# Moving the scan products of a hybrid backbone step behind the attention step of their place

### Which function is being tuned?

```python
def hgrn2_chunked(q, k, v, logf, s0):          # mixer B, a scan over chunks
    b = jnp.cumsum(lf, axis=3)
    ...
    attn = jnp.einsum("bhntk,bhntsk,bhnsk->bhnts", q, decay, k)
    o_intra = jnp.einsum("bhnts,bhnsv->bhntv", attn, v)
    kv = jnp.einsum("bhnsk,bhnsv->nbhkv", k_dec, v)
    ...

def diff_attention(q1, q2, k1, k2, v, lam):    # mixer A; C has one softmax
    p1 = jax.nn.softmax(q1 @ k1 * scale)
    p2 = jax.nn.softmax(q2 @ k2 * scale)
    return (p1 - lam * p2) @ v

x  = x + gate1 * concat(A, B, C, D) @ w_out
h2 = RMSNorm(x) * (1 + scale2) + shift2
x  = x + gate2 * MoE(h2)
```

### What does the change do?

On TensorE, VectorE and ScalarE the work of a scan unit at a place (`kd`, `gram`, `kv`, and what copies or uses them) comes behind the attention step and the dense products of that place; before, it came ahead of them. The order of the PSUM banks follows. The dense products `cq` 1, `ck` 1, `cvdu` 1 and `ada` 2 stand at the fourth place of their unit where they stood at the third; the operands of the next unit's last levels come behind the attention step of the fourth place.

```diff
--- before.py
+++ after.py
@@ -96,9 +96,9 @@
 NUNIT = len(UNITS)
 FIRST_C = NT * H
 PER_UNIT = 4
-DENSE = {(0, 0): [("cq", 0)], (0, 2): [("cq", 1)], (1, 0): [("ck", 0)], (1, 2): [("ck", 1)], (2, 0): [("cvdu", 0)],
-         (2, 2): [("cvdu", 1)], (3, 0): [("cvdu", 2)], (2, 1): [("cc",)], (3, 1): [("bo", 0)], (3, 2): [("du",)], (3, 3): [("dy",), ("nk",)],
-         (4, 0): [("ada", 0)], (4, 1): [("ada", 1)], (4, 2): [("ada", 2)], (5, 0): [("ada", 3)], (5, 1): [("ada", 4)],
+DENSE = {(0, 0): [("cq", 0)], (0, 3): [("cq", 1)], (1, 0): [("ck", 0)], (1, 3): [("ck", 1)], (2, 0): [("cvdu", 0)],
+         (2, 3): [("cvdu", 1)], (3, 0): [("cvdu", 2)], (2, 1): [("cc",)], (3, 1): [("bo", 0)], (3, 2): [("du",)], (3, 3): [("dy",), ("nk",)],
+         (4, 0): [("ada", 0)], (4, 1): [("ada", 1)], (4, 3): [("ada", 2)], (5, 0): [("ada", 3)], (5, 1): [("ada", 4)],
          (5, 2): [("mod", 4)], (5, 3): [("ada", 5), ("bo", 1), ("bo", 2)]}
 NORM_A = FIRST_C + 4
 WO_ORDER = [0, 1, 4, 5, 6, 7, 2, 3]
@@ -144,13 +144,13 @@
     jobs += [("bq", l, 0), ("bq", l, 1)] + [("av", l, t) for t in range(NT)] + [("bvg", l, t) for t in range(NT)]
     jobs += [("aT", l, w, hp) for w in range(2) for hp in range(HP)]
     for u in range(NUNIT):
-        jobs += [("kd", l, u)]
         for g in range(PER_UNIT):
-            jobs += [("gram", l, u, h2, g // 2) for h2 in range(2)] if g in (0, 2) else []
-            jobs += [("kv", l, u)] if g == 1 else []
             jobs += attend_jobs(l, PER_UNIT * u + g)
             for what in DENSE.get((u, g), []):
                 jobs += dense_jobs(l, what)
+            jobs += [("kd", l, u)] if g == 0 else []
+            jobs += [("gram", l, u, h2, g // 2) for h2 in range(2)] if g in (0, 2) else []
+            jobs += [("kv", l, u)] if g == 1 else []
     for i in range(PER_UNIT * NUNIT, len(ATT) + 3):
         jobs += attend_jobs(l, i)
     jobs += [("gbc", l, 0, s, b) for s in range(2) for b in range(2)] + [("mT", l, c) for c in (0, 1, 4, 5)]
@@ -953,13 +953,14 @@
                 for hp in range(HP):
                     copy_out(akT[:, hp, :], ("aT", l, 1, hp), 4 * P)
                 for u in range(NUNIT):
-                    keys_out(u)
                     for g in range(PER_UNIT):
-                        if g == 1 and 2 <= u + 1 < NUNIT:
-                            decays(u + 1)
                         attend(PER_UNIT * u + g)
                         for what in DENSE.get((u, g), []):
                             dense_out(what)
+                        if g == 0:
+                            keys_out(u)
+                        if g == 1 and 2 <= u + 1 < NUNIT:
+                            decays(u + 1)
                 for i in range(PER_UNIT * NUNIT, len(ATT) + 3):
                     attend(i)
                 act.wait_ge(d_st, 16 * HP * 2 * (l + 1))
@@ -1320,20 +1321,20 @@
                 operands(l, 0, range(NLEV))
                 for u in range(NUNIT):
                     for g in range(PER_UNIT):
+                        attend(PER_UNIT * u + g)
+                        for what in DENSE.get((u, g), []):
+                            if what[0] == "mod":
+                                modulation(group(*BETWEEN[l][what[1] - 1]))
                         if g == 0:
                             placed_scores(l, u, 0)
                         if g == 1:
                             states(l, u)
                         if g == 2:
                             placed_scores(l, u, 1)
+                        if g == 2 and u + 1 < NUNIT:
+                            operands(l, u + 1, range(4))
                         if g == 3 and u + 1 < NUNIT:
                             operands(l, u + 1, range(4, NLEV))
-                        attend(PER_UNIT * u + g)
-                        if g == 2 and u + 1 < NUNIT:
-                            operands(l, u + 1, range(4))
-                        for what in DENSE.get((u, g), []):
-                            if what[0] == "mod":
-                                modulation(group(*BETWEEN[l][what[1] - 1]))
                 for i in range(PER_UNIT * NUNIT, len(ATT) + 3):
                     attend(i)
                 gate_diagonals(l, 0)
@@ -1807,15 +1808,16 @@
                     moved(pe, ("av", l, t))
                     moved(pe, ("bvg", l, t))
                 for u in range(NUNIT):
-                    decayed_keys(u)
                     for g in range(PER_UNIT):
+                        attend(PER_UNIT * u + g)
+                        for what in DENSE.get((u, g), []):
+                            dense(what)
+                        if g == 0:
+                            decayed_keys(u)
                         if g in (0, 2):
                             grams(u, g // 2)
                         if g == 1:
                             key_values(u)
-                        attend(PER_UNIT * u + g)
-                        for what in DENSE.get((u, g), []):
-                            dense(what)
                 for i in range(PER_UNIT * NUNIT, len(ATT) + 3):
                     attend(i)
                 gate_spread(l, 0)
```

### What did one profiled run look like?

How to read it: one execution, slowest core, us unless ns; L and a number is a source line. 1 busy time by engine, 2 the same in 40 slices (tenths; PEclk the granted TensorE clock), 3 DMA queues, 4 the chain that set the end, 5 groups by cost and what they waited for, 6 DMA issues and landing times.

```text
span 1279.1 us, 19883 instructions
## 1 busy us (share of the span) xinstructions
PE 1187.2 (93%) x7830; PEld 542.6 (42%) x7830; DVE 522.3 (41%) x1267; ACT 429.5 (34%) x740; POOL 229.7 (18%) x339
## 2 busy tenths in 40 slices
PE   4999899899899999999989989988998999999994
PEld 1555555454433333333354655555444333333331
DVE  1384667733522122111365747575244122122217
ACT  2223444431332333333421434352222432333333
POOL 1230274210011110010200325441200011110000
PEclk9999889889899999999999998997998999999997
DMA  9839531565799999999740312055715999999971
GB/s 364 298 145 167 108 99 66 214 230 226 299 345 407 386 388 386 395 388 381 285 177 1 140 66 92 8 215 217 304 56 207 361 397 385 399 393 388 393 299 80
DMA packets 52242, 324.79 MB, mean 254 GB/s; under 512 B 7825, under 2 KB 8241, under 8 KB 33600
## 3 DMA queue, kind: packets, MB, share of 16 engines
q1 hardware_dynamic: 39296, 293.16, 59.2%
q0 software_dynamic: 11584, 25.79, 8.1%
q10 hardware_dynamic: 1280, 4.72, 0.9%
HBM read 318.50 MB, written 24.09 MB: 268 GB/s over the span
## 4 chain that ended last, share of the span: by engine, by line
PE 71%; DVE 14%; DMA 10%; issue 2%; ACT 1%; SPq 0%; DVEq 0%; ACTq 0%; POOLq 0%
PE ps L1944 33%; PE ps L1577 12%; DMA ring<-moe_w_up 7%; PE ps L1633 7%; PE ps L1834 7%; PE ps L1593 3%; DVE attT L1174 3%; PE ps L1933 3%; PE ps L1616 2%; DMA ring<-ada_w 2%; DVE dbuf L1151 2%; PE ps L1728 1%; DVE small L1279 1%; PE ps L1757 1%; DVE dbuf L1146 1%
## 5 line engine op out<-in xcount | busy, mean ns | idle before, releaser
L1944 PE MATMUL ps<-ring,dbuf 128*32 128x512 f32 x3072 | 426.0, 593 | 4.2 <-DMA ring<-moe_w_up 1.9
L1944 PE MATMUL ps<-extra,dbuf 128*32 128x512 f32 x1536 | 206.6, 592 | 1.9 <-DMA ring<-moe_w_up 1.9
L1944 PEld LDWEIGHTS ps<-ring,dbuf 128*32 128x32 f32 x3072 | 118.4, 110 | 199.9 <-issue 194.2
L1577 PE MATMUL ps<-ring,extra 128*128 128x512 f32 (+1 forms) x384 | 149.0, 548 | 0.0
L1944 PEld LDWEIGHTS ps<-extra,dbuf 128*32 128x32 f32 x1536 | 60.2, 110 | 131.8 <-issue 131.6
L1000 ACT ACTIVATE big<-ps 96x512 f32<-96x512 f32 x32 | 34.5, 1077 | 224.1 <-issue 167.5
L1633 PE MATMUL ps<-extra,ring 128*128 128x384 f32 x320 | 108.9, 499 | 0.0
L759 POOL DMA_INDIRECT expert_rows<-big,lst x28 | 26.3, 941 | 427.2 <-DVE big L1457 411.8
L1577 PEld LDWEIGHTS ps<-ring,extra 128*128 128x128 f32 x384 | 73.7, 193 | 69.3 <-issue 65.8
L1435 DVE COPY dbuf<-ps 128x384 f32<-128x384 f32 x32 | 17.8, 558 | 200.2 <-PE ps L1933 200.2
L1834 PE MATMUL ps<-ring,extra 128*128 128x512 f32 x192 | 84.3, 594 | 3.0 <-DVE extra L1344 1.8
(11 more groups left out here) (280 smaller groups left out, 1460.6 us busy)
## 6 DMA issues: line engine op xcount, KB each, us to landing
ring<-moe_w_up SPq DMA_DIRECT2D x30, 2048.0 KB
ring<-ada_w SPq DMA_DIRECT2D x24, 2048.0 KB
ring<-moe_w_down SPq DMA_DIRECT2D x18, 2048.0 KB
ring<-moe_w_gate SPq DMA_DIRECT2D x16, 2048.0 KB
extra<-moe_w_gate SPq DMA_DIRECT2D x16, 2048.0 KB
extra<-moe_w_down SPq DMA_DIRECT2D x14, 2048.0 KB, 18.0
ring<-w_in SPq DMA_DIRECT2D x12, 2048.0 KB
ring<-w_out SPq DMA_DIRECT2D x4, 2048.0 KB
```

The source lines that it names most:

```text
L1577: ins = pe.matmul(out, a, b, start=(n == 0), stop=(n == len(pairs) - 1))
L1944: return pe.matmul(p[QT * g:QT * (g + 1), :], a, w, start=start, stop=stop, tile_position=(0, QT * g))
```

### How fast was the old version?

| | before |
|---|---|
| time, median of 3 runs | 1281.07 us (1279.88 to 1282.71) |
| the profiled execution: its time, its span | 1280.95 us, 1279.1 us |
| TensorE (PE) busy | 1187.2 us, 93% of the span |
| VectorE (DVE) busy | 522.3 us, 41% |
| ScalarE (ACT) busy | 429.5 us, 34% |
| GpSimd (POOL) busy | 229.7 us, 18% |
| chain that ended last | PE 71%, DVE 14%, DMA 10% of the span |

### What happened to the run time?

Slower: a run takes 2.3% more time than it did.

The kernel after takes 1310.82 us (median of 4 runs, 1308.46 to 1315.39) beside 1281.38 us of before: a ratio of 1.0234, 95% interval 1.0208 to 1.026. It is slower by 29.4 us. The profiled execution took 1308.46 us. Before was measured again beside the experiments, at 1282.69 us and, for the last of them, 1282.46 us; each ratio goes by the before measured beside it.

A forecast was written before the change was run, and what follows sets the result against it. TensorE and VectorE set the pace by turns in the scan and attention places. About 12 us regained per layer, less 6 us given back: net about 5 us, 10 us in two layers, giving 1271 us, range 1256 to 1285 us.

The forecast's parts named there:

- The step that failed: VectorE's waits for the states' product, 12.6 us, and Gram products, 5.0 us, mostly change their name; nothing counted.
- The clock: Dense product after TensorE's gap at a unit's head: low clock loses 1.4 us, regained in three units per layer.
- TensorE's wait for operands at a unit's head: Before the transpose of decayed keys, TensorE waits 8.3 us in four waits, first layer's stage; all counted as regained.
- TensorE's transposes of probabilities: They wait while VectorE places scores, 2.69 us, between two attention steps: 2 us lost in each of three units, 6 us.
- The attention step ahead of the scan products: With a dense product, it precedes the keys' transpose so VectorE's operands are ready: about 12 us per layer regained, clock included.
- The way to the other side: New TensorE wait up to 2.69 us and clock fall in six units, both layers: 1289 us; slower had chance 0.21.
- a cut for slack: In the slower case, 49 us against 24 regained was reduced to some 8 us slower, as most units have slack.

### Why was the prediction wrong?

**The main cause.** The change put each unit's Gram products behind the dense product of their place on TensorE. With that one thing put right, the dense products moved behind the scan products and all else as changed, the kernel took 1290.56 us instead of 1310.82, beside 1282.69 us of before: 20.3 us back, of the 29.4 us lost. With the dense products' old places, the same exchange took the kernel from 1345.06 to 1303.45 us. A Gram product is short (1.16 us for 16 matmuls) and starts a chain on VectorE: placing (2.65 us for eight copies), operands, the next attention step. A dense product takes 7 to 8 us, and VectorE has no use for its result soon. The short one behind the long one makes VectorE idle through the long one, and leaves TensorE with nothing long to run while VectorE catches up: with the dense products at their old places VectorE idled for 9.16 us through one of them, and TensorE then waited 5.98 us for VectorE. The Trainium skill, in "PSUM — Partial Sum Buffer", section "Engine vs sequencer instructions", states that matmuls start and complete in program order. The trace agrees: operands that were ready at 178.35 us met their first Gram product at 187.65 us, behind a dense product of 7.09 us that needed nothing of them.

The first layer's stage, from the traces: VectorE's idle time released by TensorE's scan products or scores, summed from the waits behind 128 us; TensorE's busy time and granted clock; and the stage's length.

| kernel | VectorE idle, us | TensorE busy, us | clock | stage, us |
|---|---|---|---|---|
| before | 29.1 | 147.56 | 0.91 | 163.96 |
| only the dense products moved | 35.1 | 149.56 | 0.88 | 168.47 |
| scan products between attention and dense, new places | 32.0 | 150.00 | 0.90 | 170.57 |
| the same, old places | 37.4 | 152.22 | 0.87 | 173.90 |
| the change | 43.4 | 158.46 | 0.84 | 181.23 |
| the change, old places of the dense products | 62.9 | 158.75 | 0.84 | 197.37 |

The last two rows stand 14.3 and 33.8 us above before in VectorE's idle time, and 17.3 and 33.4 us in length. In the other rows the two figures go together less closely, so the idle time is a sign of the loss and not a measure of it. (Before has 3.4 us more ahead of the states' update that the profile puts down to no engine; with them the change adds 10.9 us of idle time.)

**The step that failed.** The prediction said that VectorE's waits mostly change their name, as the Gram products now stand behind the dense product, and counted nothing for it. The name changed, but the size did too: 29.1 us became 43.4 in the first layer. And the waits ended at another point of VectorE's work. A wait for the product of keys and values, before, came with the first scores of the unit already placed; the wait for Gram products, after, comes with the placing, and all that follows it, still to do. In the third unit VectorE idled through the same dense product in both kernels, for 7.65 us before and 6.83 us after. But before it had placed the unit's first scores by 175.55 us, ahead of that dense product, which began at 176.86 us:

```profile
174.58 0.97 DVE L1174 COPY_PREDICATED attT<-mk,ps 128x128 f32<-128x128 uint16 x3
```

After, the dense product began at 180.52 us, and the placing at 188.91 us, behind it.

**The clock**, a second term that failed. The prediction counted 1.4 us regained in each of three units, some 4 us per layer, for a clock that falls less after TensorE's gaps. It fell more: over the stages from 0.91 to 0.84 and 0.86, and TensorE was busy 10.9 us longer in the first layer and 5.8 us in the second, 16.7 of the 28.6 us by which the two stages grew. With the dense products put behind the scan products it was busy for 150.00 and 150.16 us at 0.90, so 11.8 of the 16.7 us went with that exchange. No run holds the clock fixed; that it fell because of the hand-overs that came late is argued from these figures.

**Where the mechanism was right.** TensorE's wait for operands at a unit's head was to go, 8.3 us: it went to 0.2 us. TensorE's transposes of probabilities were to wait for VectorE, 6 us per layer: in the first layer that wait rose from 2.1 to 8.0 us, by 5.9. So these two terms had their size. But the first was no gain in time. With the dense products moved alone, and the scan products still first, the wait at a unit's head fell to 0.2 us as well; that of the transposes rose to 10.9 us, and the kernel took 1288.57 us. TensorE's other waits, for which nothing was counted, rose from 4.5 to 11.8 us; 4.2 us of that stand behind one held instruction of VectorE, below.

**The dense products' places.** They were moved to the fourth place of a unit. Alone, in the old order, that took 1288.57 us, about 6 us more (ratio 1.0046, 1.0032 to 1.0061); within the new order it saves 34 us (1345.06 to 1310.82). The prediction gave it no term. At the third place the second group of Gram products would stand behind them too.

**The attention step ahead of the scan products**, the part that the prediction took for the gain, brought none: with it and the dense products last the ratio to before was 1.0069, without it 1.0046, both on the new places, intervals overlapping; on the old places it cost about 21 us (1303.45 us). Why there, no run separates.

**The way to the other side** that was named, TensorE's new wait in every unit, gave 1289 us, after a cut for slack that no row gave. It named one of the two engines that wait, and fell short of the 1310.82 us measured. Its sum without that cut, 25 us over before, would have come nearer by luck: it had 2.69 us of new wait in each of six units, some 16 us per layer, where 5.9 us were measured.

### What carries over to other kernels?

Where engines hand work back and forth in fixed orders, put the short product that the other engine waits for ahead of the long one that nobody needs soon, and let the long one cover the other engine's answer. When a reorder moves a wait rather than removes it, ask what is still to be done on the waiting engine when the wait ends: idle time costs more if a chain of work starts only behind it, as in the third unit here, where VectorE idled about as long through the same dense product in both kernels. A wait that is gone from one instruction may stand at the next: with the dense products moved alone 8.1 us left the heads of the units, 8.8 us more turned up at the transposes, and the kernel was no faster. A placement table tuned for one order has to be judged again in the other; here the same move cost 6 us in one and saved 34 us in the other.

### What did the runs show of the hardware?

A VectorE instruction on two columns took 4.42 us, with a median of 0.169 us for that line, while GpSimd added the mask over 2048 columns. The timeline of the kernel after:

```profile
192.66 4.49 POOL L679 TENSOR_TENSOR extra<-extra,const 128x2048 f32<-128x2048 f32 x1 [5.43 <-DMA extra<-skew_rows]
...
192.76 4.42 DVE L1281 TENSOR_SCALAR small<-small 128x2 f32<-128x2 f32 x1
...
197.99 1.64 PE L1729 MATMUL ps<-ring 32*128 32x384 f32 x2 [5.49 <-ACT ring L920]
```

VectorE's row looks busy for 4.42 us, though it does the work of 0.169 us; it ends with GpSimd's. In four other kernels of this case, in which the addition fell otherwise, the same line took 3.55, 3.31, 1.72 and 0.98 us in the first layer, and each time ended within 0.04 us of the addition's end; the two reductions out of PSUM just ahead of it, which ran in the main beside the addition, took their usual 1.15 us each time. In the kernel after, TensorE waits 5.49 us behind the held instruction. Before, the same addition ran from 181.06 to 185.57 us, while VectorE waited 7.65 us for TensorE, and held up nothing. With the addition cut to 64 columns (0.319 us) no instruction of the line took over 0.291 us, and the changed kernel fell from 1310.82 to 1304.48 us. The Trainium skill, "SBUF — State Buffer", section "Who interferes with whom", states that the two engines share a port pair which one holds for a whole instruction while the other fully blocks, and names `tensor_scalar` among the instructions that can take it. The trace agrees in this instruction.

Not every pair collides. In the kernel before, VectorE's copies out of PSUM (0.29 us for a plain one, 0.97 us for three under masks) ran beside GpSimd's instructions of 1.47 and 1.81 us at their usual length:

```profile
247.36 1.47 POOL L706 TENSOR_TENSOR big<-big,small 128x768 f32<-128x768 f32 x1 [15.44 <-DVEq L1315]
...
247.61 0.97 DVE L1174 COPY_PREDICATED attT<-mk,ps 128x128 f32<-128x128 uint16 x3
```

After, the same two instructions of GpSimd met three products of VectorE from SBUF (line 1152), which took 3.66 us together, where three of them took 1.29 us elsewhere. So a reorder can move a collision onto an engine's busy stretch without touching either instruction.
